# Short chunk 4 goes through projection, transpose and choice ahead of chunk 3; places and entries follow the last residual

**Profiler page.** How to read it: one execution, slowest core, us unless ns; L and a number is a source line. 1 busy time by engine, 2 the same in 40 slices (tenths; PEclk the granted TensorE clock), 3 DMA queues, 4 the chain that set the end, 5 groups by cost and what they waited for, 6 DMA issues and landing times.

```text
span 595.5 us, 7845 instructions
## 1 busy us (share of the span) xinstructions
PE 543.0 (91%) x3097; PEld 331.7 (56%) x3098; DVE 289.7 (49%) x496; ACT 165.8 (28%) x263; POOL 112.9 (19%) x181
## 2 busy tenths in 40 slices
PE   6999999999999999799999799899999977778993
PEld 5679999999766644344554663443443433323331
DVE  2862899999877656462465851121111210011147
ACT  4413113221866776552210200111111111101113
POOL 3100000302451333400101111121221221112103
PEclk9999999999999999899999688999999999989997
DMA  8804644400501700049752879999999999999995
GB/s 294 223 1 141 223 167 153 132 1 10 211 19 60 284 0 1 0 112 422 268 216 97 301 251 426 393 417 425 428 421 418 426 425 422 418 421 422 415 371 170
DMA packets 44763, 148.93 MB, mean 250 GB/s; under 512 B 7124, under 2 KB 23532, under 8 KB 36279
## 3 DMA queue, kind: packets, MB, share of 16 engines
q1 hardware_dynamic: 40263, 139.63, 60.8%
q0 software_dynamic: 4464, 8.80, 3.9%
HBM read 136.29 MB, written 19.59 MB: 262 GB/s over the span
## 4 chain that ended last, share of the span: by engine, by line
PE 59%; DMA 22%; DVE 7%; ACT 4%; SPq 3%; issue 3%; POOL 1%; DVEq 0%; POOLq 0%; ACTq 0%
PE ps L992 17%; DMA big<-in_w_expert_out 12%; PE ps L1220 9%; DMA cw<-h_dram,low 7%; PE ps L1400 6%; PE ps L1425 5%; PE ps L957 3%; SPq L636 2%; PE ps L1104 2%; PE ps L1381 2%; PE ps L1101 2%; DMA y_dram<-cw,low 1%; DVE big L1912 1%; PE ps L1063 1%; PE ps L945 1%
## 5 line engine op out<-in xcount | busy, mean ns | idle before, releaser
L1834 DVE SCALAR_TENSOR_TENSOR big<-low,cwt,big 128x590 f32<-128x590 f32 x120 | 94.3, 843 | 0.4
L2211 DVE TENSOR_TENSOR low<-low,ps 128x256 f32<-128x256 f32 x16 | 6.7, 421 | 171.3 <-ACT low L1696 171.3
L1400 PE MATMUL ps<-big,low 128*64 128x512 f32 x320 | 85.0, 593 | 5.1 <-issue 3.9
L992 PE MATMUL ps<-cw_r 128*128 128x288 f32 x256 | 73.0, 295 | 0.0
L992 PE MATMUL ps<-low_r,cw_r 128*128 128x288 f32 x256 | 72.8, 294 | 0.0
L992 PE MATMUL ps<-cw_r,big_r 128*128 128x288 f32 x256 | 72.8, 294 | 0.0
L1425 PE MATMUL ps<-big,low 128*64 128x512 f32 x160 | 46.6, 626 | 11.6 <-DMA big<-in_w_expert_out 4.7
L1220 PE MATMUL ps<-cw,low 128*128 128x512 f32 x128 | 56.5, 594 | 0.0
L1400 PEld LDWEIGHTS ps<-big,low 128*64 128x64 f32 x320 | 29.5, 137 | 47.7 <-issue 47.6
L992 PEld LDWEIGHTS ps<-cw_r 128*128 128x128 f32 x256 | 47.4, 188 | 0.4 <-issue 0.4
L992 PEld LDWEIGHTS ps<-cw_r,big_r 128*128 128x128 f32 x256 | 47.2, 188 | 0.0
(11 more groups left out here) (283 smaller groups left out, 859.1 us busy)
## 6 DMA issues: line engine op xcount, KB each, us to landing
big<-in_w_expert_in SPq DMA_DIRECT2D x16, 2048.0 KB, 18.4
big<-in_w_expert_out SPq DMA_DIRECT2D x20, 1024.0 KB, 24.1
big<-in_w_in SPq DMA_DIRECT2D x20, 512.0 KB, 5.6
low<-in_w_expert_out SPq DMA_DIRECT2D x8, 1024.0 KB, 27.7
low<-in_w_expert_in SPq DMA_DIRECT2D x4, 2048.0 KB, 20.3
cw<-in_w_expert_in SPq DMA_DIRECT2D x4, 2048.0 KB, 23.7
low<-in_w_expert_in SPq DMA_DIRECT2D x4, 1536.0 KB, 20.6
big<-in_w_expert_in SPq DMA_DIRECT2D x6, 1024.0 KB, 31.9
```

The lines of the kernel that those rows point to most:

```text
L992: return pe.matmul(ps[:, proj_bank(j) + half, 0:HALF], w[:, k, :], h[:, k, cols], start=first, stop=last, skip_group_check=True)
L1400: mm = pe.matmul(ps[TILE * half:TILE * half + TILE, gu_bank(g), :], xt[:, k, TILE * half:TILE * half + TILE], wi_at(2 * g + half, k), star ...
L1834: ins = dve.scalar_tensor_tensor(conv[:, i, :], u[:, i, j:j + CW], cwt[:, i, j:j + 1], conv[:, i, :], ALU.mult, ALU.add)
```

**Starting point.**

| what | before |
|---|---|
| time, three runs | 596.0 to 597.97 us, median 597.37 |
| profiled execution, its own time / span | 597.72 / 595.5 us |
| TensorE matmul busy, share of the span | 543.0 us, 91% |
| VectorE / ScalarE / GpSimd busy | 289.7 / 165.8 / 112.9 us |
| one half of a full chunk's projection (8 k), L1220 | 6.95 us |
| 8 transposes of one chunk, L1273 | 0.88 us (chunk 4: 1.13) |
| 8 logit products of one chunk, L1286 | 1.7 to 1.9 us |
| copy of the transposed rows, L1660, full / short chunk | 1.01 / 0.59 us |
| `choose` of chunk 0, first to last instruction | 306.62 to 309.21 us |
| last projection ends; last product of the table ends | 327.11; 341.70 us |
| first gather issued; its rows begin to be transposed | 343.12; 346.70 us |
| PE clock at 303 to 327, 327 to 334, 334 to 342, 342 to 348 us | 1.00, 0.89, 0.50, 0.66 of full speed |

**Task.**

```python
h = rmsnorm(x, g_mix); a_val, a_gate, q, k, v = split(h @ w_in)
a_out = silu(layernorm(causal_dwconv(a_val * sigmoid(a_gate))))   # 512 channels
b_out = head_rmsnorm(stick_breaking(q, k_all, v_all))             # 8 heads x 64
x = x + concat(a_out, b_out) @ w_out                              # the projection of this change
hf = rmsnorm(x, g_ffn)
g_sel = argmax(hf @ w_rg + b_rg)                 # 1 of 4 groups
top_p, top_i = top_k(softmax(le_sel), 2)         # 2 of the 8 experts of that group
for e in range(32):
    gu = hf @ w_e_in[e]                          # 1024 x 512 weights for each expert
    out += gates[:, e] * ((silu(gu[:, :256]) * gu[:, 256:]) @ w_e_out[e])
y = rmsnorm(x + out, g_final)
```

**Modification.** Chunks now take turns in the order 0, 1, 2, 4, 3. `TURN` gives each chunk's place in that order, and buffers and semaphore counts go by it. Chunk 4 is projected into banks 6 and 7, chunk 3 into banks 2 and 3. The projection of chunk 3 is cut into four pieces, with the transpose, logits and positions of chunk 4 and the positions of chunk 2 between them. On ScalarE the squares of chunk 4 stand ahead of the copy of chunk 2's transposed rows. On VectorE all places and entries, and `place_at` of chunk 4, stand behind the last residual.

```diff
@@ -394,6 +394,10 @@
         lnr_done = sem("lnr_done")
         lnv_ready = sem("lnv_ready")
 
+        ORDER = (0, 1, 2, 4, 3)
+        TURN = tuple(ORDER.index(c) for c in range(NC))
+        X2_AT = (1, 2, 3, 6, 5)
+
         N_CONST = 16
         EARLY_CONST = 9
 
@@ -601,15 +605,15 @@
             sp.wait_ge(mixb_ready, NC)
             sp.wait_ge(small_stored, 16 * 8)
             load_wi(0)
-            for c in range(NC):
-                if c == 4:
+            for s, c in enumerate(ORDER):
+                if s == 4:
                     sp.wait_ge(res_done, NC)
                     load_wi(4)
-                sp.wait_ge(h2_ready, c + 1)
-                sp.dma_start(h2_dram[P * c:P * c + ROWS[c], :], h2[c % 2][0:ROWS[c], :]).then_inc(h2_stored[c % 2], 16)
-                if c == 1:
+                sp.wait_ge(h2_ready, s + 1)
+                sp.dma_start(h2_dram[P * c:P * c + ROWS[c], :], h2[s % 2][0:ROWS[c], :]).then_inc(h2_stored[s % 2], 16)
+                if s == 1:
                     load_wi(1)
-                elif c == 2:
+                elif s == 2:
                     load_wo(0)
             load_wi(6)
             sp.wait_ge(logit_done, NC)
@@ -812,8 +816,8 @@
             pool.memset(early(258, NC + 2 * NC), 0.0).then_inc(zero_ready, 1)
             pool.memset(ent[0], 0.0).then_inc(zero_ready, 1)
             pool.memset(ent[1], 0.0).then_inc(zero_ready, 1)
-            for c in range(NC):
-                if c == 4:
+            for c in ORDER:
+                if c == ORDER[-1]:
                     pool.wait_ge(res_done, NC)
                     pool.memset(cw[:, 0:1024 * ROW_BUFS], 0.0).then_inc(zero_ready, 1)
                 root(stat[0:ROWS[c], 32 + c:33 + c])
...
@@ -1263,14 +1267,15 @@
             project(1, (7,))
             def turn_h2(c):
                 w = ROWS[c]
-                pe.wait_ge(h2_ready, c + 1)
-                if c >= 1:
-                    pe.wait_ge(h2t_ready, c)
+                s = TURN[c]
+                pe.wait_ge(h2_ready, s + 1)
+                if s >= 1:
+                    pe.wait_ge(h2t_ready, s)
                 else:
                     pe.wait_ge(co_ready, 2)
                 pt = ps[:, 0:2, :].rearrange("p b (k t) -> p (b k) t", t=P)
                 for k in range(KD):
-                    mm = pe.transpose(pt[:, k, 0:w], h2[c % 2][0:w, P * k:P * k + P], ident[0:w, 0:w])
+                    mm = pe.transpose(pt[:, k, 0:w], h2[s % 2][0:w, P * k:P * k + P], ident[0:w, 0:w])
                 mm.then_inc(h2_turned, 1)
 
             def logits(c):
@@ -1278,22 +1283,22 @@
                 if c == 0:
                     pe.wait_ge(router_loaded, 16 * 5)
                     pe.wait_ge(mixb_ready, NC)
-                if c >= 2:
-                    pe.wait_ge(at_ready, c - 1)
-                w = ROWS[c]
-                pe.wait_ge(h2t_ready, c + 1)
+                s, w = TURN[c], ROWS[c]
+                if s >= 2:
+                    pe.wait_ge(at_ready, s - 1)
+                pe.wait_ge(h2t_ready, s + 1)
                 for k in range(KD):
-                    mm = pe.matmul(ps[0:w, 4 + c % 2, 0:36], h2t[c % 2][:, k, 0:w], wrt[:, k, :],
+                    mm = pe.matmul(ps[0:w, 4 + s % 2, 0:36], h2t[s % 2][:, k, 0:w], wrt[:, k, :],
                                    start=k == 0, stop=k == KD - 1, skip_group_check=True)
                 mm.then_inc(logit_done, 1)
 
             def positions(c):
 
-                w = ROWS[c]
-                pe.wait_ge(picks_ready, c + 1)
-                for a in range(c + 1):
+                s, w = TURN[c], ROWS[c]
+                pe.wait_ge(picks_ready, s + 1)
+                for a in ORDER[0:s + 1]:
                     r = ROWS[a]
-                    mm = pe.matmul(ps[0:w, 4 + c % 2, 64:64 + NE], (tril if a == c else onesb)[0:r, 0:w],
+                    mm = pe.matmul(ps[0:w, 4 + s % 2, 64:64 + NE], (tril if a == c else onesb)[0:r, 0:w],
                                    mb[0:r, NE * a:NE * a + NE], start=a == 0, stop=a == c, skip_group_check=True)
                 mm.then_inc(pos_done, 1)
 
@@ -1309,16 +1314,16 @@
             def table(c):
 
                 w = ROWS[c]
-                pe.wait_ge(places_ready, c + 1)
-                pe.wait_ge(entries_ready, c + 1)
+                pe.wait_ge(places_ready, TURN[c] + 1)
+                pe.wait_ge(entries_ready, TURN[c] + 1)
                 if c == 0:
-                    pe.wait_ge(x2_ready, 4)
+                    pe.wait_ge(x2_ready, X2_AT[4])
                 for half in range(2):
                     for k in range(2):
                         mm = pe.matmul(ps[TILE * half:TILE * half + TILE, 6, 0:2 * PAIRS], place[c][0:w, k, :],
                                        entry[c][0:w, k].rearrange("p f (g h) -> p h f g", h=2)[:, half],
-                                       start=k == 0 and c == 0, stop=k == 1 and c == NC - 1, skip_group_check=True)
-                if c == NC - 1:
+                                       start=k == 0 and c == 0, stop=k == 1 and c == ORDER[-1], skip_group_check=True)
+                if c == ORDER[-1]:
                     mm.then_inc(tab_summed, 1)
 
             def gate_table():
@@ -1349,27 +1354,27 @@
             project(2, LATE[2:], (1,))
             logits(1)
             pe.wait_ge(x2_ready, 2)
-            project(3, LATE, (0,))
+            project(4, LATE)
             turn_h2(2)
             positions(0)
-            project(3, LATE, (1,))
             positions(1)
             logits(2)
             pe.wait_ge(x2_ready, 3)
-            project(4, LATE)
+            project(3, LATE[0:4], (0,))
+            turn_h2(4)
+            project(3, LATE[4:], (0,))
+            positions(2)
+            logits(4)
+            project(3, LATE[0:6], (1,))
+            positions(4)
+            project(3, LATE[6:], (1,))
+            busy(6)
             turn_h2(3)
-            positions(2)
-            pe.wait_ge(x2_ready, 4)
-            busy(6)
             logits(3)
-            turn_h2(4)
-            logits(4)
+            for c in (0, 1, 2, 4):
+                table(c)
             positions(3)
-            for c in range(2):
-                table(c)
-            positions(4)
-            for c in range(2, NC):
-                table(c)
+            table(3)
             totals()
             busy(WARM)
 
@@ -1654,22 +1659,23 @@
 
             def copy_h2t(c):
                 w = ROWS[c]
-                act.wait_ge(h2_turned, c + 1)
-                if c >= 2:
-                    act.wait_ge(logit_done, c - 1)
-                act.copy(h2t[c % 2][:, :, 0:w],
+                s = TURN[c]
+                act.wait_ge(h2_turned, s + 1)
+                if s >= 2:
+                    act.wait_ge(logit_done, s - 1)
+                act.copy(h2t[s % 2][:, :, 0:w],
                          ps[:, 0:2, :].rearrange("p b (k t) -> p (b k) t", t=P)[:, :, 0:w]).then_inc(h2t_ready, 1)
 
             def sumsq_x2(c):
                 w = ROWS[c]
-                act.wait_ge(x2_ready, c + 1)
+                act.wait_ge(x2_ready, 4 if c == 4 else X2_AT[c])
                 if c >= 1:
-                    act.wait_ge(ssq2_ready, c)
+                    act.wait_ge(ssq2_ready, 3 if c == 4 else X2_AT[c] - 1)
                 if w == P:
                     square_sum(sq2[0:w, :], x[0:w, c, :], stat[0:w, 8 + c:9 + c]).then_inc(ssq2_ready, 1)
                     return
                 square_sum(sq2[0:w, 0:512], x[0:w, c, 0:512], stat[0:w, 8 + c:9 + c]).then_inc(ssq2_ready, 1)
-                act.wait_ge(x2_ready, NC + 1)
+                act.wait_ge(x2_ready, X2_AT[4])
                 square_sum(sq2[0:w, 512:1024], x[0:w, c, 512:1024], stat[0:w, 45:46]).then_inc(ssq2_ready, 1)
 
             act.preload_act_table_set("natural_log_exp_and_others")
@@ -1678,11 +1684,11 @@
             copy_h2t(0)
             copy_h2t(1)
             sumsq_x2(2)
+            sumsq_x2(4)
             copy_h2t(2)
+            copy_h2t(4)
             sumsq_x2(3)
-            sumsq_x2(4)
             copy_h2t(3)
-            copy_h2t(4)
             act.wait_ge(gsub_ready, 3)
             act.activation(gex, gex, ACT.Exp).then_inc(gexp_ready, 1)
             act.activation(sm[:, 15:20], sm[:, 15:20], ACT.Exp).then_inc(gexp_ready, 1)
@@ -2026,42 +2032,40 @@
             def residual(c):
 
                 w = ROWS[c]
-                dve.wait_ge(res_done, c + 1)
+                dve.wait_ge(res_done, TURN[c] + 1)
                 if w == P:
                     dve.tensor_tensor(x[0:w, c, :].rearrange("p (a n) -> p a n", a=2), x[0:w, c, :].rearrange("p (a n) -> p a n", a=2),
-                                      ps[0:w, (4, 6, 2, 6)[c]:(6, 8, 4, 8)[c], :], ALU.add).then_inc(x2_ready, 1)
+                                      ps[0:w, (4, 6, 2, 2)[c]:(6, 8, 4, 4)[c], :], ALU.add).then_inc(x2_ready, 1)
                 else:
                     for n in range(2):
                         cols = slice(512 * n, 512 * n + 512)
```

(57 more changed lines are left out.)

**Predicted.** It took the expert stages after the table to be bound by the weight stream. 3.7 + 4.0 - 1.1 = 6.6 us, plus 1 us for half clock, on 597.4 us gave 605.0 us, range 601.0 to 608.0.

**After the run.** The kernel now needs 1.9% more time.

The changed kernel takes 607.83 us (median of four runs, 606.01 to 611.36), against 597.01 us for the kernel before (median of four). The ratio is 1.0194 with a 95% interval of 1.0165 to 1.0223: slower by 11.6 us, and 9.9 to 13.3 by the interval. The two medians alone differ by 10.8 us; the times against before that follow are taken from the ratios.

A forecast was written before the change was run, and what follows sets the result against it.

The forecast's parts named there:

- the tail: From the last projection's end to the table: the chain was to take 13.5 us instead of 14.6, winning 1.1.
- the half clock behind the wait: After TensorE's stall, half clock was to slow the first pieces of chunk 3's projection, put at 1 us.
- What bounds the later stages: After the table, the expert weight stream binds, nearly all behind the first gather; a later table moves the end as much.
- Slack in these stages: Later expert stages absorb the delay as DMA engines catch up; time stays 597.4 us; chance within 0.3% was 0.05.
- The new wait: TensorE stands 4.0 us ahead of chunk 2's logits, from 311.7 to 315.7 us, for ScalarE's copy behind chunk 4's squares.
- Work moved ahead: Chunk 4's transpose, logits, positions and chunk 2's positions precede the last projection's end: 3.7 us, ending near 330.8, not 327.1.
- The start of the wait: TensorE reaches chunk 2's logits near 311.7 us: chunk 4's projection takes 7.04 us from 303.4, the transposes 0.9.
- The work on places: On the chain after the last projection, this work fits into waits; position, place and table were put at 1.8 us.

**Why the prediction was wrong in size and right in direction.**

The main cause of the loss is a wait of TensorE that the change made on ScalarE, together with the half clock (TensorE is granted 0.50 of its full clock) that follows it. The change put the squares of chunk 4 ahead of the copy of chunk 2's transposed rows, and TensorE needs that copy for its next instruction, the logits of chunk 2. The squares in turn wait for chunk 4's residual, which VectorE begins only at 312.80 us. Of the 11.9 us by which the table came later, counted from the same start, the wait makes 3.9 and the half clock behind it 3.1; with only this changed in the old order (there chunk 3's squares go ahead of the copy), the last projection ended 7.0 us later and the kernel took 605.46 us, 7.2 us above the kernel before. The table counts from the start of chunk 1's transposes to the end of the last projection, and from there (the tail) to the last product of the table; each stretch is from one profiled execution. An idle product is a multiplication whose result nobody reads, put in to keep TensorE busy.

| us | to the last projection's end | tail to the table | time against before |
|---|---|---|---|
| before | 31.61 | 14.59 | |
| changed | 41.84 | 16.28 | +11.6 |
| changed, copy ahead of the squares | 37.32 | 15.99 | +6.2 |
| changed, the wait filled with idle products | 38.70 | 16.55 | +8.6 |
| changed, copy first and projection matmuls in place of the wait | 34.82 | 16.18 | +4.9 |
| changed, 20 instead of 6 idle products ahead of the last transposes | 43.09 | 14.07 | +9.7 |
| changed, copy first, projection matmuls in place of the wait, and the 20 idle products | 34.80 | 15.04 | +2.6 |
| old order with the wait alone | 38.57 | 14.62 | +7.2 |

The last column is the ratio less 1, times 597.4 us. Two terms of the prediction failed: the tail, which it let win 1.1 us and which lost 1.7, and the half clock behind the wait, taken at 1 us where it cost 3.1.

- **What bounds the later stages: right.** The prediction took the expert stages to be bound by the weight stream, which starts behind the first gather, so that a later table moves the end as much. The table was complete 12.2 us later, the first rows were there 12.0 us later, the last load of `w_expert_out` was issued 11.2 us later, and the span is 11.4 us longer. Slack in these stages, which it named as the strongest way to be wrong, took up 1 us at most.
- **The new wait: right, 4.0 us forecast, 3.9 measured.** It is the difference between the run with the wait filled and the one without it (38.70 - 34.82); in the trace TensorE waits 3.72 us. The chain of residual, squares and copy was read from the order on ScalarE and VectorE, and it starts chunk 2's logits at 316.00 us against 315.7 forecast. The start of the wait was put at 311.7 us, though the terms named for it, 303.4 + 7.04 + 0.9, give 311.3; it was 312.3, as TensorE first waited 0.30 us for chunk 1's picks. The Trainium skill, Perfetto Trace Analysis, section Tensor Engine Instruction, says that ScalarE and VectorE are strict FIFO; the trace agrees, as the copy (0.99 us) starts only at 314.87 us behind chunk 4's squares, although the transposes that it reads had ended at 311.74 and ScalarE was idle up to 313.52. With chunk 3's squares put ahead of the same copy in the old order, that kernel became 7.2 us slower.
- **Work moved ahead: 3.7 us forecast, 3.2 measured, near by luck.** The prediction took chunk 4's logits at 1.9 us and its transposes at 1.1. These were durations at half clock. At full clock they take 1.05 and 0.64 us on the chain, and with the positions the moved work is 2.1 us. Two terms that the prediction didn't have make up most of the rest, read from the run without the wait: chunk 3's projection, cut into pieces, takes 14.5 us on the chain instead of 13.9, and from chunk 2's transposes to the positions of chunk 1 it is 1.5 us instead of 0.9, with 0.30 us of waiting for chunk 1's picks.
- **The half clock behind the wait: mechanism right, size wrong.** Forecast was 1 us; it cost 3.1 us (41.84 with the wait, 38.70 with the wait filled). In another execution of the same wait, that of the kernel with 20 idle products in the tail, it was 4.4 us (43.09). The granted clock went from 1.00 to 0.50 from 316 to 320 us. The 16 logit matmuls took 3.60 us and the eight projection matmuls behind them 5.01; with the wait filled they took 1.95 and 3.51. The prediction had put the loss on the projection's first pieces only, and none on the logits. The Trainium skill, TensorE: Matmul & The Clock Gate, section What's actually happening, describes just two levels, 1.2 GHz when idle and 2.4 GHz when busy. The means of 0.75 (320 to 325 us in the changed kernel) and 0.73 (312 to 316 us with the copy put first) agree, as matmuls at one speed are followed there by matmuls at the other.
- **The tail: wrong in sign.** This is the largest miss. The prediction let the tail win 1.1 us, from 14.6 to 13.5; it lost 1.7, to 16.28. It took the transposes, copy and logits of the last chunk, now a full one, at 4.1 us, from full-clock rows; but TensorE runs at half level there (0.54 from 342 to 353 us), as it did in the kernel before (0.50 from 334 to 342 us, a row that the prediction had). Transposes of 1.68 and logits of 3.61 us with the copy's 1.02 make over 6. In the kernel before it was a short chunk that went through at half clock, with transposes of 1.13 and logits of 1.91 us. TensorE had been idle for 3.68 us ahead of these transposes. With 20 idle products there the gap was 0.57 us, the transposes took 1.09 and the logits 1.95, and the tail was 14.07 us: 2.2 of the 2.8 us missed are the clock, and the other 0.6 is spread over steps that were each taken up to 0.3 us too short. The work on places did fit into waits, as forecast: from the end of the last choice to the table it took 2.2 us instead of 2.9. But the tail of 14.07 us at full clock stands against 14.59 at half. In the kernel before VectorE waited 0.55 us for chunk 4's logits:

```profile
332.46 1.11 PE L1273 MATMUL ps<-ident,low 64*128 64x64 f32 x8 [0.18 <-DVE low L2067]
...
334.34 1.90 PE L1286 MATMUL ps<-low 128*64 128x36 f32 x16 [0.77 <-ACT low L1660]
...
336.28 0.19 DVE L2074 TENSOR_TENSOR low<-ps,bias 64x36 f32<-64x36 f32 x1 [0.55 <-PE ps L1286]
```

Faster logits could take no more than this wait out of its tail, which gives about 14.0 us for it at full clock, an estimate of mine that no run tested. By it the full chunk at the end wins nothing.

The sum as measured is 3.2 us of work and gaps ahead of the projection's end, 3.9 of waiting, 3.1 of half clock behind it, and 1.7 in the tail, 11.9 us up to the table; the forecast was 3.7 + 4.0 + 1.0 - 1.1 = 7.6. The time of 607.83 us lies at the upper edge of the range of 601.0 to 608.0, and by the ratio, 597.37 x 1.0194 = 609.0 us (607.2 to 610.7 by its interval), above it. The order of chunks alone is the smaller part: without the wait and with the 20 idle products in the tail the kernel was still slower than before by 2.6 us (0.28 to 0.59%). The traces show where: 3.2 us more up to the last projection's end and 0.4 more in the tail. In the kernel before, the last full chunk's transposes and logits ran between 327.0 and 332.3 us, while VectorE worked on the short chunk's residual and scaled rows. In the new order they stand on the chain in the tail, and the short chunk's stand on the chain ahead of it.

**What to carry to other kernels.**

When a chunk is moved in one engine's order, go through the other engines' orders and ask of each instruction what it now stands behind: here one exchanged pair of lines on ScalarE cost TensorE a wait of 3.9 us and 3.1 us of half clock. Take a TensorE duration from a row at the clock that the stretch will have, and of the size of operand that it will have: a full chunk's logits took 1.95 us at full and 3.60 at half level, a short chunk's 1.12 and 1.91. A gap that can't be closed can be filled: 13 idle products in a wait of unchanged length gave back 3.0 us. Cutting a run of matmuls into pieces has a price of its own: the projection cut into five pieces took 14.5 us on the chain instead of 13.9.

**What was not expected of the hardware.**

- TensorE fell to half level without a long wait. With gaps of just 0.31 and 0.65 us between transposes, position counts and logits the next eight projection matmuls took 5.38 us instead of 3.68, in the kernel with the copy put first (granted clock 0.73 from 312 to 316 us). With a gap of 0.30 us and the projection's matmuls right behind it, the clock stayed at 1.00. And with 26 matmuls of 128 columns between gaps of 0.32 and 0.73 us it stayed at 1.00 as well. Which part of the work between the gaps decides this was not tested.
- The length of the slow spell behind the same wait varies between executions: the same eight matmuls took 5.01 us in one and 6.28 in another with the same program up to there. In the tail, with the same 20 idle products ahead, the last logits took 1.95 us in one kernel and 2.91 in another. The runs of the changed kernel lie 606.01 to 611.36 us; how much of that spread is the clock was not measured.
